# The fifth chunk's convolution moved from TensorE to VectorE, and the decoding convolution moved in between scan items

### Which function is being tuned?

```python
def mixer_block(u, ...):
    proj = u @ w_in
    glu = proj[..., :C_CONF] * jax.nn.sigmoid(proj[..., C_CONF:o1])
    cconv, new_cbuf = causal_dwconv(glu, cbuf, conf_dw_w, conf_dw_b)      # K_CONF = 31 taps per channel
    a_out = jax.nn.silu(layernorm(cconv, conf_ln_g, conf_ln_b))
    z = proj[..., o1:o2]
    xbc, new_mbuf = causal_dwconv(proj[..., o2:o3], mbuf, ssm_conv_w, ssm_conv_b)   # 4 taps
    xbc = jax.nn.silu(xbc)
    ...
    y, new_sh = ssd_scan(xs, dt, a_neg, bm, cm, sh)
    ...
    m_out = rmsnorm(y * jax.nn.silu(z), ssm_norm_g)      # in 4 groups
    out = jnp.concatenate([a_out, m_out], axis=-1) @ w_out
    return out, new_cbuf, new_mbuf, new_sh

def layer(...):
    h = h + mixer_block(rmsnorm(h, g_mix), ...)
    h = h + hier_moe(rmsnorm(h, g_ffn), ...)             # 16 experts, top 2 in a group
    h = h + (p @ w_ple) * jax.nn.sigmoid(rmsnorm(h, g_ple) @ w_ple_gate)
```

### What was edited?

PE_CONV loses chunk 4, so its matmuls, its store and its shifted loads go away, and BANK, AFTER_ITEM and the semaphores are set to match. VectorE does chunk 4 in three pieces: taps 0 to 11 before conv_x(12), taps 12 to 20 before conv_x(14), and taps 21 to 30 after decode_conv_x; its odd taps are gathered in a part of cbm. The decoding convolution is cut in two, which are done in scan items 0 and 1, and its product lies over its own input (so it waits for the store of that). The first difference of the scan stands before scale_x(0), the sum for the layer norm's mean comes one item later, and ScalarE's outer_products(0) no longer waits for the decoding convolution.

```diff
@@ -71,19 +71,19 @@
 W_IN_ORDER = [(c[0], int(c[1])) for c in "g0 x0 x1 g1 x2 x3 g2 g3 x4 x5 g4 g5 x6 x7 g6 g7 z0 z1 z2 z3".split()]
-PE_CONV = [4, 5, 6, 7]
+PE_CONV = [5, 6, 7]
 SEQ = [(kind, i, q) for kind, i in W_IN_ORDER[:16] for q in range(2)]
-SEQ += [("c", 4, 0), ("c", 5, 0), ("z", 0, 0), ("z", 0, 1), ("c", 6, 0), ("z", 1, 0), ("c", 7, 0), ("z", 1, 1)]
+SEQ += [("c", 5, 0), ("z", 0, 0), ("z", 0, 1), ("c", 6, 0), ("z", 1, 0), ("c", 7, 0), ("z", 1, 1)]
 SEQ += [("z", i, q) for i in (2, 3) for q in range(2)]
 POS = {item: n for n, item in enumerate(SEQ)}
 NFIRST = 32
 NSEQ = len(SEQ)
-BANK = [n % 4 if n < NFIRST - 4 else n % 2 for n in range(NSEQ)]
+BANK = [n % 4 if n < NFIRST - 4 else (n + 1) % 2 for n in range(NSEQ)]
 BEFORE = [max((m for m in range(n) if BANK[m] == BANK[n]), default=-1) for n in range(NSEQ)]
 SLOT_DONE = [POS[kind, i, 1] + 1 for kind, i in W_IN_ORDER]
-AFTER_ITEM = [range(34, 36), range(36, 38)] + [range(36 + i, 37 + i) for i in range(2, 8)]
+AFTER_ITEM = [range(34, 36)] + [range(35 + i, 36 + i) for i in range(1, 8)]
 Z_SILU = POS["z", 3, 0]
 DECODE_ACT = [1, 2, 3, 5]
@@ -359,13 +359,13 @@
         row_psum = sem("row_psum")
         row_ready = [sem(f"row_ready{b}") for b in range(2)]
-        glu_stored = [sem(f"glu_stored{q}") for q in range(len(PE_CONV))]
+        glu_stored = [sem(f"glu_stored{q}") for q in range(4)]
         x4_loaded = [sem(f"x4_loaded{q}") for q in range(2)]
         taps_loaded = sem("taps_loaded")
...
             "ea": glu_stored[0], "asg": glu_stored[1], "cat": glu_stored[2], "u": glu_stored[3],
             "ple": x4_loaded[0], "rows": x4_loaded[1], "first": taps_loaded}
-        LOADED_BASE = {11: 16, 3: 16, 6: 16, "first": 16 * 16, "ea": 16, "asg": 16, "cat": 16, "u": 16, "ple": 128, "rows": 128}
+        LOADED_BASE = {11: 16, 3: 16, 6: 16, "first": 16 * 16, "ea": 16, "asg": 16, "cat": 16, "ple": 128, "rows": 64}
         y_done = [sem(f"y_done{o}") for o in range(2)]
         moe_used = [sem(f"moe_used{i}") for i in range(MOER - 1)] + [y_done[1]]
@@ -417,7 +417,7 @@
                         w = params[32 * i:32 * i + 32, PRM["conv_w"][0]:PRM["conv_w"][0] + KD * KC]
                         w = w.rearrange("p (j k) -> p j k", j=KD)[:, PE_CONV[0]:, 8 * g:8 * g + n]
-                        sp.dma_start(tap_w[32 * g:32 * g + 32, :, i, 0:n], w).then_inc(taps_loaded, 16)
+                        sp.dma_start(tap_w[32 * g:32 * g + 32, 0:len(PE_CONV), i, 0:n], w).then_inc(taps_loaded, 16)
             def store_glu(j):
@@ -500,9 +500,9 @@
                 src = w_in[n] if n < NWIN else w_out[(n - NWIN + NWOUT // 2) % NWOUT]
                 sp.dma_start(ring[:, n % MIXR, :], src).then_inc(mix_loaded[n % MIXR], 16)
-                for j in {13: (4,), 14: (5,), 17: (6,), 18: (7,)}.get(n, ()):
+                for j in {14: (5,), 17: (6,), 18: (7,)}.get(n, ()):
                     store_glu(j)
-                for j in {14: (4,), 15: (5,), 18: (6, 7)}.get(n, ()):
+                for j in {15: (5,), 18: (6, 7)}.get(n, ()):
                     spread_glu(j)
                 for late in {19: (25, 26), 20: (27,)}.get(n, ()):
@@ -643,7 +643,6 @@
                 spread_b(gr)
                 spread_c(gr)
-            make_taps(3)
             for i in range(KD):
                 if i == STATES:
@@ -818,8 +817,6 @@
                 act.wait_ge(b_loaded[i // 2 % 2], 16 * (i // 4 + 1))
-                if i == 0:
-                    act.wait_ge(conv_s_done, 1)
                 if i >= 3:
                     act.wait_ge(snew_ready, i - 2)
@@ -830,7 +827,7 @@
                 a.activation(xbc[:, m:m + 2, 0:NPR], xbc[:, m:m + 2, 0:NPR], ACT.Silu).then_inc(xbc_ready, 1)
             act.wait_ge(xconv_done, NX // 2 + 1)
-            act.wait_ge(conv_done, KD - len(PE_CONV))
+            act.wait_ge(conv_done, 4)
             a.activation(xbc[:, 0:KD, NPR:T], xbc[:, 0:KD, NPR:T], ACT.Silu)
             a.activation(bc_cols.rearrange("p (m b) -> p m b", m=8), xbc[:, KD:NX, NPR:T], ACT.Silu).then_inc(xbc_ready, 1)
@@ -1470,10 +1467,15 @@
                 dve.wait_ge(glu_ready, KD)
-                prod_s = scratch[:, 6200:6200 + KD * KC * NSM]
+                dve.wait_ge(out_conf, 32)
+                prod_s = scratch[:, 14336:14336 + KD * KC * NSM]
                 link(v.tensor_tensor(prod_s.rearrange("p (a b) -> p a b", b=NSM),
                                      glu_s.rearrange("p j k b -> p (j k) b"),
                                      cw.unsqueeze(2).to_broadcast([P, KD * KC, NSM]), ALU.mult))
+            def decode_conv_sum():
+                prod_s = scratch[:, 14336:14336 + KD * KC * NSM]
                 link(v.tensor_reduce(cat[:, 0:KD, NPR:T], prod_s.rearrange("p (j k b) -> p j b k", j=KD, k=KC), AX.X,
                                      ALU.add))
@@ -1504,13 +1506,15 @@
             def conv(j, k0, k1):
+                odd = cbm[:, 1, 0:2, :].rearrange("p a b -> p (a b)") if j == 4 else prod[:, :]
                 if k0 == 0:
                     dve.wait_ge(glu_ready, j + 1)
...
                 for k in range(k0, k1):
                     src, w, q = glu[:, j, k:k + NPR], par("conv_w", j * KC + k), k % 2
-                    acc = prod[:, :] if q else cat[:, j, 0:NPR]
+                    acc = odd if q else cat[:, j, 0:NPR]
                     if k < 2:
                         ins = v.tensor_scalar(acc, src, w, None if q else par("conv_b", j), ALU.mult,
@@ -1520,7 +1524,7 @@
                 if k1 == KC:
                     dve.wait_ge(dve_self, at_tap[0])
-                    v.tensor_tensor(cat[:, j, 0:NPR], cat[:, j, 0:NPR], prod[:, :], ALU.add).then_inc(conv_done, 1)
+                    v.tensor_tensor(cat[:, j, 0:NPR], cat[:, j, 0:NPR], odd, ALU.add).then_inc(conv_done, 1)
@@ -1529,10 +1533,14 @@
                     v.tensor_tensor(hs[:, E, 0:NPR], hs[:, DT, 0:NPR], hs[:, DEC, 0:NPR], ALU.mult).then_inc(hrow_ready, 1)
                 conv(j, 0, KC)
+                if j == 3:
+                    conv(4, 0, 12)
                 conv_x(4 * q)
+                if j == 3:
+                    conv(4, 12, 21)
                 conv_x(4 * q + 2)
             decode_conv_x()
-            decode_conv()
+            conv(4, 21, KC)
             dve.wait_ge(htok_psum, 1)
@@ -1550,6 +1558,19 @@
                 ins.then_inc(xtok_ready, 1)
+            def difference(i):
+                c, gr = divmod(i, NG)
+                dve.wait_ge(acs_loaded[i % NACS], NACS_BASE[i % NACS] + 16 * (i // NACS + 1))
+                if i >= 2:
+                    dve.wait_ge(y_psum, i - 1)
+                for r in range(4):
+                    hd = 4 * gr + r
+                    ins = v.tensor_scalar(mexp[:, i % 2, r, :], acs[i % NACS][:, r, :],
+                                          htok[:, 4 + c, hd:hd + 1], 0.0, ALU.add, ALU.min)
+                ins.then_inc(dif_ready, 1)
+            difference(0)
             scale_x(0)
             scale_x(1)
@@ -1589,18 +1610,6 @@
                 ins.then_inc(y_ready, 1)
-            def difference(i):
-                c, gr = divmod(i, NG)
-                dve.wait_ge(acs_loaded[i % NACS], NACS_BASE[i % NACS] + 16 * (i // NACS + 1))
-                if i >= 2:
-                    dve.wait_ge(y_psum, i - 1)
-                for r in range(4):
-                    hd = 4 * gr + r
-                    ins = v.tensor_scalar(mexp[:, i % 2, r, :], acs[i % NACS][:, r, :],
-                                          htok[:, 4 + c, hd:hd + 1], 0.0, ALU.add, ALU.min)
-                ins.then_inc(dif_ready, 1)
             def decode(i):
@@ -1621,7 +1630,6 @@
             v.tensor_tensor(dtx[:, :, :], xbc[:, 0:KD, NPR:T], chd[:, :, 0:8], ALU.mult).then_inc(dtx_ready, 1)
-            difference(0)
             for i in range(2 * NG):
                 if i == NG:
@@ -1637,7 +1645,11 @@
                         v.tensor_tensor(cat[:, j:j + 2, :], cat[:, j:j + 2, :],
                                         ps[:, 7, 0:T].unsqueeze(1).to_broadcast([P, 2, T]), ALU.mult).then_inc(ln_n, 1)
+                if i == 0:
+                    decode_conv()
                 if i == 1:
+                    decode_conv_sum()
+                if i == 2:
                     dve.wait_ge(proj_evac, POS["c", 5, 0] + 1)
                     dve.wait_ge(conv_s_done, 1)
...
```

### What did one profiled run look like?

The page is one execution under the profiler, slowest core; times in us unless marked ns, Lnnn a source line. Parts: engine busy times, 40 slices in busy tenths (PEclk is TensorE's granted clock), DMA queues, the critical chain, the costliest instruction groups (busy, mean ns, idle before and its releaser), DMA issues.

```text
span 547.3 us, 7196 instructions
## 1 busy us (share of the span) xinstructions
PE 516.4 (94%) x2667; PEld 336.6 (61%) x2667; DVE 238.8 (44%) x696; ACT 163.6 (30%) x384; POOL 86.4 (16%) x106
## 2 busy tenths in 40 slices
PE   4999999999899899989899899999999999979993
PEld 3788888886676688878764335353443535335882
DVE  1799897663766964522442003031121303013643
ACT  3211311014348789522422111020201010104433
POOL 5001061802414334530000100000000000000000
PEclk9999999999899999999999999999999999999997
DMA  8933334497896989799648999999999999998002
GB/s 335 296 138 135 146 147 150 137 266 232 229 303 202 355 277 416 260 410 422 261 154 300 400 414 418 418 416 423 413 422 418 417 417 422 418 414 364 2 1 79
DMA packets 37714, 162.06 MB, mean 296 GB/s; under 512 B 6557, under 2 KB 13533, under 8 KB 23472
## 3 DMA queue, kind: packets, MB, share of 16 engines
q1 hardware_dynamic: 27216, 140.28, 66.6%
q0 software_dynamic: 5920, 18.96, 9.7%
q10 hardware_dynamic: 4544, 2.37, 1.7%
HBM read 155.06 MB, written 8.84 MB: 299 GB/s over the span
## 4 chain that ended last, share of the span: by engine, by line
PE 71%; SPq 12%; DVE 5%; DMA 4%; ACT 2%; issue 2%; POOL 2%; DVEq 0%; POOLq 0%; ACTq 0%
PE ps L1053 23%; SPq L452 12%; PE ps L1317 11%; PE ps L1157 10%; PE ps L1348 6%; PE ps L1393 5%; DMA ea<-in_w_moe 4%; PE ps L1297 3%; PE ps L1220 1%; PE ps L1262 1%; PE ps L1020 1%; POOL ring L588 1%; PE ps L1255 1%; DVE cat L1477 1%; PE ps L1044 1%
## 5 line engine op out<-in xcount | busy, mean ns | idle before, releaser
L1053 PE MATMUL ps<-u,ring 128*128 128x264 f32 x640 | 143.9, 386 | 0.0
L1053 PEld LDWEIGHTS ps<-u,ring 128*128 128x128 f32 x640 | 121.4, 190 | 21.5 <-issue 0.8
L1317 PE MATMUL ps<-ring,xraw 128*64 128x512 f32 x328 | 82.7, 593 | 1.0 <-DMA ring<-in_w_moe 1.0
L1847 DVE TENSOR_TENSOR xraw<-xraw,ps 128x512 f32<-128x512 f32 x8 | 5.5, 687 | 152.1 <-PE ps L1317 152.1
L1157 PE MATMUL ps<-cat,ring 128*128 128x264 f32 x256 | 58.0, 387 | 1.5 <-DVE cat L1691 1.5
L1317 PEld LDWEIGHTS ps<-ring,xraw 128*64 128x64 f32 x328 | 27.5, 137 | 46.7 <-issue 42.6
L1157 PEld LDWEIGHTS ps<-cat,ring 128*128 128x128 f32 x256 | 48.4, 190 | 10.6 <-DVE cat L1691 1.9
L1348 PE MATMUL ps<-ring,xraw 128*64 128x512 f32 x176 | 50.0, 596 | 0.7 <-ACT xraw L963 0.7
L689 POOL DMA_INDIRECT xbc<-u_rows,slot_tok x8 | 8.0, 1000 | 215.8 <-DVE slot_tok L1844 215.8
L611 POOL TENSOR_TENSOR glu<-asg 128x256 f32<-128x256 f32 x8 | 21.4, 2669 | 95.2 <-ACT asg L762 95.2
L1839 DVE TENSOR_TENSOR h<-h,ps 128x264 f32<-128x264 f32 x64 | 27.2, 428 | 11.7 <-PE ps L1297 11.1
(11 more groups left out here) (333 smaller groups left out, 687.3 us busy)
## 6 DMA issues: line engine op xcount, KB each, us to landing
ring<-in_w_moe SPq DMA_DIRECT2D x63, 1024.0 KB, 19.8
ring<-in_w_in SPq DMA_DIRECT2D x20, 1024.0 KB, 5.5
ring<-in_w_out SPq DMA_DIRECT2D x8, 1024.0 KB, 8.1
cat<-in_w_moe SPq DMA_DIRECT2D x5, 1024.0 KB, 24.5
u<-in_w_moe SPq DMA_DIRECT2D x5, 1024.0 KB, 19.3
xbc<-in_w_moe SPq DMA_DIRECT2D x5, 1024.0 KB, 21.5
hs<-in_w_moe SPq DMA_DIRECT2D x6, 768.0 KB, 19.1
ring<-in_state_s POOLq DMA_DIRECT2D x8, 512.0 KB, 10.5
```

What stands on the lines that cost most here:

```text
L1053: ins = mm(ps[:, BANK[n], 0:T], wv[:, k, q * P:(q + 1) * P], u[:, k, :], start=(k == 0), stop=(k == KD - 1))
L1317: ins = mm(ps[e * CAP:(e + 1) * CAP, gu, :], xg[:, 4 * hf + k, e * CAP:(e + 1) * CAP], quarter(j, k), start=(hf == 0 and k == 0), stop=(hf ...
```

### What were the times without the change?

| what | value |
|---|---|
| time, median of 3 runs | 547.87 us (547.24 to 548.41) |
| the profiled execution: its own time, and its span | 549.05 us, 547.3 us |
| busy share of the span: TensorE, VectorE, ScalarE, GpSimd | 94%, 44%, 30%, 16% |
| TensorE's convolution of one chunk | 64 matmuls, 3.7 us |
| TensorE's projection of 128 columns | 8 matmuls, 3.6 us |
| VectorE idle between convolutions: from 105.05, from 113.14 and from 122.67 us | 4.77, 3.79 and 9.47 us |
| VectorE's taps of chunk 3 (31, and the closing addition) | 92.04 to 105.05 us, 0.40 us from one tap to the next |
| GpSimd's GLU product of one chunk | 0.72 us; that of chunk 4, beside VectorE's taps, 9.16 us |
| ScalarE's first state update (decay, outer_products) | 158.37 to 163.15 us |
| scan items 0, 1, 2, 3 and 4 start on TensorE at | 149.12, 157.46, 166.03, 171.69 and 178.70 us |
| the output projection starts at | 202.46 us |
| TensorE's granted clock, 142 to 146 us | 0.58 and 0.56 in its two halves |

### What was predicted before the run?

TensorE was taken to bound the mixer; one convolution of 3.67 us leaves it, but the scan from item 3 on is 0 to 0.8 us late: 547.9 + 0.4 = 548.3 us. Predicted 548.2 us, range 544.6 to 550.2.

### What happened to the run time?

The kernel now needs 1.8% more time.

The changed kernel takes 558.41 us (median of 4 runs, 555.0 to 559.26), the kernel before 547.56 us in the same comparison (546.86 to 548.41). The ratio is 1.0179, with a 95% interval of 1.0147 to 1.0211. The profiled execution of the changed kernel took 559.26 us, with a span of 557.5 us.

What follows compares the result with a forecast made beforehand.

Steps and rivals of the forecast that it cites:

- VectorE's idle stretches take chunk 4's taps: Before the scan, pieces of 12, 9 and 10 taps at about 0.4 us fill VectorE's idle 4.77, 3.79 and 9.47 us.
- the first scan item comes late, because the difference ahead of the scaling waits for loaded rows,: At scan item 0: rows issued at 132.7 land at 142.3, scaling starts at 143.2 instead of 140.6, item about 2.5 us late.
- the removed convolution makes up for it two items on: Two items after scan item 0, TensorE is about 1.2 us ahead, with one convolution of 3.67 us taken off it.
- item 3 then starts at 171.6 to 172.5 us, and all goes on as before,: Scan item 3, at 171.69 before, waits for VectorE's decoding of the first state; from there 0 to 0.8 us late.
- a term of the sum: In the scan, ScalarE's first state update, ended at about 163.1 before, comes some 2.7 us later, behind a convolution's evacuation.
- GpSimd's product of 0.72 us that took 9.16 us beside VectorE's taps: Slower case: GpSimd's GLU product held up by the longer run of taps, up to 550 us; chance of slower 0.30.

### Why was the prediction wrong?

The prediction said 548.2 us, no change (its sum gave 548.3); measured were 558.41 us against 547.56, 1.8% slower. The main cause is that GpSimd's additions to the decoding states, which the change moved to other moments, hold up VectorE. With write-only fills in place of the additions, which leaves the decoding states uncomputed, the changed kernel took 549.15 us, 9.3 us less, while the same replacement in the kernel before won nothing (547.55 us against 547.57). Of the 9.3 us, 7.0 lie between scan items 0 and 4 in the two profiles (33.31 us with the additions, 26.27 with the fills); about 0.7 of these are won because the fills are shorter than an addition.

- **That VectorE's idle stretches take chunk 4's taps** was right. The three pieces ended at about 129 us, 3 us before VectorE's next work, and GpSimd's product of chunk 5 nearly kept its length (0.77 us, where 0.72 us was usual). The first tap was already held up beside an addition of GpSimd, 1.98 us where the first tap of an earlier chunk took 0.41 us; the idle time took that up.
- **That the first scan item comes late, because the difference ahead of the scaling waits for loaded rows,** was right, and its size a little short: 3.45 us, forecast were 2.5 us. The load took 10.5 us instead of 9.6. With the difference put back behind the scaling, item 0 started 3.2 us sooner and the kernel took 552.07 us, 6.3 us less; 1.6 us of these are the routing stage, where the clock of TensorE fell in the changed kernel's profile and not in this one. So this wait is the second cause in size; the shift is carried to the end of the scan, and the collisions stayed as they were without it.
- **That the removed convolution makes up for it two items on** was right, with the later load taken off: item 2 started at 165.85 us, 0.2 us ahead of the 166.03 us before; forecast were 1.2 us.
- **That item 3 then starts at 171.6 to 172.5 us, and all goes on as before,** was the step that failed. It started at 176.12 us and item 4 at 185.88 us, 7.2 us late. The sum took VectorE's operations at the lengths that the rows of the kernel before show. Three of them were stretched by an addition of GpSimd that ran beside them: 0.43 to 2.52, 0.23 to 2.39 and 0.87 to 2.98 us, 6.4 us in all. During TensorE's wait of 5.38 us, which came of it, the granted clock fell to 0.50, the lower of its two levels (1.2 of 2.4 GHz), and it was back only shortly before 180 us, which made the work from item 3 to the next projection 1.7 us longer. A smaller part is a term of the sum: ScalarE's first state update came 3.6 us later and not 2.7 us, as item 0 was later than forecast. The decoding of the first state, which began at 168.21 us before, needs the addition behind that update; the addition ended at 169.41 us, and the decoding began at 170.47 us. An estimate from these rows: of the 4.4 us that item 3 is late, the late update took 1.2 us, the first stretched operation 1.0 us and the second 2.2 us. The prediction had seen the two engines collide, but only the other way round (GpSimd's product of 0.72 us that took 9.16 us beside VectorE's taps).
- **Why the additions had waited harmlessly before:** in the kernel before they started at 163.23, 171.81 and 177.88 us, where VectorE was waiting or worked on an operand in PSUM (the third met another operation for its first 0.6 us and was itself the one held, 2.79 for 2.35 us). The change moved two things past each other: ScalarE's first state update came 3.6 us later (161.98 for 158.37 us), behind the evacuation of a convolution, and the sum for the layer norm's mean came an item later, just where the first addition now ran. With the sum alone put back one item, the same operations at another moment, the kernel took 552.73 us, 5.7 us less.
- **The move of the chunk by itself** is not what costs the 10.9 us: with nothing else changed the kernel took 551.09 us, 3.5 us more than before. There item 3 started 2.65 us sooner than before, and by item 4 that was lost, 2.1 us of it to one stretched operation (3.00 us for 0.87) and the rest beside a clock that had fallen again; 2.0 of the 3.5 us were lost in the routing stage, where its profile shows the clock at 0.50 from 276 to 278 us.

In the Trainium skill's page "SBUF — State Buffer", section "Who interferes with whom", an instruction of VectorE with two inputs in SBUF contends with one of GpSimd that reads SBUF, but not with one that only writes it, and the one that issues second fully blocks until the first is done; copies and tensor_scalar can contend as well, in a mode that takes both ports. The traces agree on the operands: 2.52 us instead of 0.43 beside an addition and 0.44 us beside a fill for the same sum of two inputs, 2.98 us instead of 0.87 for the tensor_scalar of the difference (one of its four parts took 2.39 us, where 0.28 us was usual), and a subtraction with one operand in PSUM that kept its 2.35 us. On the order of issue they agree in part: the stretched sum began 0.35 us behind its addition, but the stretched operation on eight columns began 0.04 us ahead of its addition and was held all the same.

What is left of the 10.9 us, beside the 7.2 us by which item 4 was late: the changed kernel lost 1.4 us in the output projection, where a load of weights landed later (issued at 209.8 us, it took 16.2 us, and TensorE sat idle for 1.2 us until 226.15 us; in the kernel before it took 14.0 us and nothing waited; with fills the idle time was 1.5 us), and 1.6 us in the routing stage, where TensorE's clock fell to 0.52 and 0.63 from 282 to 286 us. Such a fall shows in the profiles of three kernels (the changed one, the one with chunk 6's convolution behind item 1, the chunk's move alone) and not in the other five, and all eight have the same wait of 1.6 us just ahead. It may be what spreads the changed kernel's runs (555.0 to 559.3 us); what brings it on in one execution and not in another was not settled. Taken one at a time, the fills won 9.3 us, the difference's old place 6.3 and the sum's old place 5.7; these gains overlap and can't be added.

### What carries over to other kernels?

Before work is moved between VectorE's and GpSimd's operations, note which of the two engines' operations run at the same time, and from where they read: an addition of 2.35 us on GpSimd costs nothing in VectorE's waits and up to its whole length beside an operation between SBUF buffers. Idle time is not free to fill where the other engine had been using it. And an operation that waits for a DMA should not stand in an engine's order ahead of work that is ready; here that cost 3.2 us at the first scan item.

### What did the runs show that was not expected?

The size of VectorE's operation doesn't matter for the hold: a copy of four columns (0.16 us) took 2.32 us in the kernel with chunk 6's convolution moved back behind item 1, and an operation on eight columns (0.23 us) took 2.39 us in the changed kernel. What counts in these rows is where the operands are: GpSimd's third addition in the kernel before ran beside VectorE's subtraction with an operand in PSUM, which took 2.35 us as in the changed kernel, where no addition ran beside it; and beside the second addition a copy out of PSUM kept its 0.42 us.

A fall of TensorE's clock can be a second price of a wait: within the wait of 5.38 us the granted clock fell to 0.50, and the work behind it took 1.7 us longer, so that the wait cost TensorE about 7 us. Not every wait of some length brings it. In the kernel with the sum put back one item, TensorE waited 2.58 us ahead of item 4 and the clock stayed at 1.00; in the one with chunk 6's convolution moved back, a wait of 2.68 us at the same place was followed by 0.50 from 184 to 186 us, and the projection half behind it took 5.28 us instead of 3.72. What decides between the two was not settled.
